# RWKV-7 chunk scan: 64x64 products per head in diagonal tiles, instead of 128x128 block-diagonal pairs

**Profile.** One profiled execution on the slowest core, in us unless ns is written; L12 is line 12 of the kernel. 1 busy time (PEld: TensorE's weight loads), 2 busy tenths in 40 slices (PEclk: granted clock), 3 DMA queues, 4 the chain that ended last, 5 costly groups with the idle time before them and its releaser, 6 DMA issues.

```text
span 1974.5 us, 27849 instructions; the slowest of 8 cores (1942.1 to 1974.5 us)
## 1 busy us (share of the span) xinstructions
PE 1683.9 (85%) x11068; PEld 1369.6 (69%) x11068; DVE 1061.0 (54%) x2645; ACT 407.2 (21%) x1063; POOL 454.7 (23%) x382
## 2 busy tenths in 40 slices
PE   3878849988888759999999999999979896829986
PEld 1834539988858538999999999999967644213332
DVE  1943384555425886666666666665237534283333
ACT  3422432222305311111111111111034310210000
POOL 0600012321106111222222222222015103006552
PEclk8985669999888767999999999999989896858998
DMA  9664000000144554999999999999762301609994
GB/s 284 212 193 152 0 0 1 2 1 1 41 173 182 203 200 153 319 326 325 323 325 320 324 320 330 323 312 330 263 249 96 132 39 43 255 23 315 311 305 158
DMA packets 58899, 388.29 MB, mean 197 GB/s; under 512 B 8445, under 2 KB 9214, under 8 KB 43666
## 3 DMA queue, kind: packets, MB, share of 16 engines
q1 hardware_dynamic: 20018, 244.67, 35.8%
q0 software_dynamic: 38752, 141.83, 23.0%
HBM read 385.90 MB, written 0.57 MB: 196 GB/s over the span
## 4 chain that ended last, share of the span: by engine, by line
PE 64%; DVE 16%; DMA 12%; ACT 4%; issue 2%; POOL 1%; SPq 0%; another core or an unknown queue 0%; DVEq 0%; ACTq 0%; POOLq 0%
PE psum L1037 14%; PE psum L1048 14%; PE psum L852 7%; DMA ring<-in_stream 5%; DMA ring<-in_u_rows,shared 5%; PE psum L681 3%; PE psum L1014 3%; DMA arena<-in_v_rows,shared 2%; PE psum L1294 2%; PE psum L689 2%; PE psum L1166 2%; PE psum L1237 1%; PE psum L1286 1%; PE psum L638 1%; DVE arena L1899 1%
## 5 line engine op out<-in xcount | busy, mean ns | idle before, releaser
L1037 PE MATMUL psum<-hT,ring 128*128 128x176 f32 x2048 | 357.4, 319 | 1.7 <-DMA ring<-in_stream 1.0
L1048 PE MATMUL psum<-shared,ring 128*128 128x176 f32 x2048 | 338.4, 315 | 3.3 <-DVE shared L1838 3.3
L1037 PEld LDWEIGHTS psum<-hT,ring 128*128 128x128 f32 x2048 | 315.3, 192 | 3.1 <-DMA ring<-in_stream 2.2
L1048 PEld LDWEIGHTS psum<-shared,ring 128*128 128x128 f32 x2048 | 313.2, 191 | 3.6 <-DVE shared L1838 3.6
L1802 DVE TENSOR_REDUCE arena<-psum 128x128 f32<-128x384 f32 x154 | 85.9, 558 | 187.4 <-PE psum L1014 165.0
L571 POOL DMA_INDIRECT arena<-in_u_rows,shared x80 | 76.1, 952 | 350.7 <-DVE arena L1810 349.8
L2012 DVE SCALAR_TENSOR_TENSOR arena<-ring,psum 128x1024 f32<-128x1024 f32 x52 | 63.5, 1221 | 112.5 <-DMA ring<-in_u_rows,shared 91.7
L2338 ACT ACTIVATE shared<-psum 128x176 f32<-128x176 f32 x128 | 40.5, 317 | 401.6 <-PE psum L1037 401.6
L852 PE MATMUL psum<-arena 128*128 128x128 f32 (+1 forms) x640 | 86.3, 290 | 34.2 <-DVE arena L1556 31.6
L571 POOL DMA_INDIRECT arena<-in_v_rows,shared x80 | 75.1, 939 | 167.2 <-DVE shared L1818 140.6
L638 PE MATMUL psum<-ring,condB 128*32 128x512 f32 x384 | 63.5, 807 | 51.5 <-DMA ring<-in_stream 46.5
(11 more groups left out here) (480 smaller groups left out, 2654.8 us busy)
## 6 DMA issues: line engine op xcount, KB each, us to landing
ring<-in_stream SPq DMA_DIRECT2D x114, 2048.0 KB
ring<-in_dft SPq DMA_DIRECT2D x1, 2048.0 KB
arena<-in_u_rows,shared POOLq DMA_INDIRECT x80
arena<-in_v_rows,shared POOLq DMA_INDIRECT x80
arena<-in_filter POOLq DMA_DIRECT2D x1, 1216.0 KB, 10.0
x<-in_x SPq DMA_DIRECT2D x1, 1024.0 KB, 20.7
shared<-in_masks SPq DMA_DIRECT2D x1, 1024.0 KB
arena<-in_window POOLq DMA_DIRECT2D x1, 1024.0 KB, 17.5
```

The source lines that it names most:

```text
L1037: ins = mm(psum[:, HBANK[n % 2], 0:DENSE], u[:, k * P:(k + 1) * P], hT[:, k, 0:DENSE], start=k == 0, stop=k == KD - 1)
L1048: ins = mm(psum[:, c // 2, DENSE * (c % 2):DENSE * (c % 2 + 1)], v[:, c * P:(c + 1) * P], gw[:, n % 2, :], start=n == 0 and c % 2 == 0, st ...
```

**Starting point.**

- time, median of 3 runs: 2024.32 us (1960.22 to 2065.36)
- span of the profiled execution: 1974.5 us on its slowest core, core 1 (others 1942.1 to 1961.9)
- TensorE busy: 1683.9 us (85%), 11,068 records
- VectorE, ScalarE, GpSimd busy: 1061.0, 407.2 and 454.7 us
- chain that ended last: TensorE 64%, VectorE 16%, DMA 12%, ScalarE 4%, issue 2%
- mean granted clock of TensorE: 0.883 on core 1; 0.893 as median of either die
- stretch 400 to 460 us (in the scan): TensorE busy 54.1 us of 60, clock 1.00, DMA 0
- stretch 522 to 555 us (after it): TensorE busy 26.2 us of 33, clock 0.53, DMA 57%

**Reference program.**

```python
def rwkv7_scan(r, w, k, v, a, b, s0, reverse):
    def step(s, inp):
        r_t, w_t, k_t, v_t, a_t, b_t = inp
        sa = jnp.einsum('bhvk,bhk->bhv', s, a_t)
        s = s * w_t[:, :, None, :] + sa[..., None] * b_t[:, :, None, :] + v_t[..., None] * k_t[:, :, None, :]
        return s, jnp.einsum('bhvk,bhk->bhv', s, r_t)
...
    y = ys[0] + ys[1]
    mean = jnp.mean(y, axis=-1, keepdims=True)
    var = jnp.mean(jnp.square(y - mean), axis=-1, keepdims=True)
    yn = ((y - mean) * lax.rsqrt(var + LNX_EPS)).reshape(B, L, RW_DIM) * lnx_g + lnx_b
    gate = jax.nn.sigmoid(gd) @ g2
    rw_out = ((yn + (bonus[0] + bonus[1]).reshape(B, L, RW_DIM)) * gate).astype(h.dtype)
```

**Modification.** Each head has a 64x64 product of its own. `by_head` issues, for each pair of heads, one product on partitions 0 to 63 (output on partitions 0 to 63) and one on 64 to 127, so that the two use the diagonal tiles of the array. The block-diagonal copies `ex`, `zexp` and `bexp` are gone with the engine work that filled and zeroed them; operands are read from `tilde`, `rkv`, `bonus_w` and `yc` directly. Transients are 256 columns instead of 512, both directions fit in `arena`, and `ring` is not scratch any more: the two `scratch` jobs are removed. The transposes of k and b become products with the stacked identity.

```diff
-JOB_COUNTS = [[("mod0", 4), ("in", 5), ("small", 1), ("mod0a", 1), ("mod0b", 3), ("mod0c", 2), ("mod0d", 2), ("scratch", 2), ("out", 2),
+JOB_COUNTS = [[("mod0", 4), ("in", 5), ("small", 1), ("mod0a", 1), ("mod0b", 3), ("mod0c", 2), ("mod0d", 2), ("out", 2),
...
         tr0 = 17920
-        flat = ring[:, 1:3, :].rearrange("p s n -> p (s n)")
-        assert [SLOT_OF[j] for j in SCRATCH] == [1, 2]
-
-        def transients(base, sa):
-            m = [base[:, 2560 + 512 * n:3072 + 512 * n] for n in range(10)]
-            return [base[:, 0:2560].rearrange("p (n m c) -> p n m c", n=5, m=PAIRS)] + m + [
-                base[:, 7680:7936], base[:, 7936:8192], sa]
-        scan_mem = [transients(arena[:, tr0:tr0 + 8192], area(tr0 + 8192, 256)), transients(flat, area(3072, 256))]
+        SCAN_TILES = 13
+        scan_mem = [[area(tr0 + PAIRS * CH * (SCAN_TILES * d + n), PAIRS * CH) for n in range(SCAN_TILES)]
+                    for d in range(2)]
...
+        HALF = [slice(0, CH), slice(CH, P)]
...
             def block_masks(stage, i):
                 for lev, d in [(lev, d) for lev in range(1, 6) for d in range(2)]:
-                    ex, NT, NTm, Tm, TT, Pm, KT, RkT, RbT, ktok, btok, Vt, Xt, SA = scan_mem[d]
+                    NT, NTm, Tm, TT, Pm, KT, RkT, RbT, ktok, btok, Vt, Xt, SA = scan_mem[d]
...
-                    m = masks[:, lev + 6 * d, :].unsqueeze(1).to_broadcast([P, PAIRS, P])
+                    m = masks[:, lev + 6 * d, :].unsqueeze(1).to_broadcast([P, PAIRS, CH])
                     nc.gpsimd.tensor_tensor(blocks(NTm), blocks(NT), m, ALU.mult).then_inc(s("ntm_ready%d" % d), 1)
 
-            for n in range(2):
-                bank_full(pool, "mod0d", row_group("mod0d", n))
-            nc.gpsimd.memset(scan_mem[1][0], 0.0).then_inc(s("scan_zeroed1"), 1)
             pool.wait_ge(s("dir_done"), 1)
-            nc.gpsimd.memset(scan_mem[0][0], 0.0).then_inc(s("scan_zeroed0"), 1)
             nc.gpsimd.memset(y, 0.0).then_inc(s("y_zeroed"), 1)
...
+            def by_head(b, m, terms):
+
+                for n, (lhsT, rhs) in enumerate(terms):
+                    for h in HALF:
+                        ins = mm(b[h, m * CH:(m + 1) * CH], lhsT[h], rhs[h], start=n == 0, stop=n == len(terms) - 1)
+                return ins
+
+            def scan_item(stage, i, d, base, chunk):
+                NT, NTm, Tm, TT, Pm, KT, RkT, RbT, ktok, btok, Vt, Xt, SA = scan_mem[d]
+                cs = slice(chunk * CH, (chunk + 1) * CH)
+                r_, a_, b_, k_ = (tilde[:, 4 * d + n, :, cs] for n in range(4))
+                v_ = rkv[:, 8:12, cs]
                 S = ST[:, d]
-                def pairs(g, lhsT, rhs, n=P):
+                def pairs(g, *terms):
                     b = bank_free(pe, stage, sg(d, g), i)
                     for m in range(PAIRS):
-                        ins = mm(b[:, m * n:(m + 1) * n], lhsT(m), rhs(m), start=True, stop=True)
+                        ins = by_head(b, m, [(lhsT(m), rhs(m)) for lhsT, rhs in terms])
                     full(ins, sg(d, g))
-                def sl(ap, n=P):
-                    return lambda m: ap[:, m * n:(m + 1) * n]
+                def sl(ap):
+                    return lambda m: ap[:, m * CH:(m + 1) * CH]
...
-                pe.wait_ge(s("expanded%d" % d), i * 5 + (5 * base + 5))
-                pairs(0, pr(a_), pr(b_))
-                pairs(1, pr(b_), pr(a_))
-                pairs(2, pr(k_), pr(a_))
-                pairs(3, pr(k_), pr(r_))
-                pairs(4, pr(b_), pr(r_))
-                b = bank_free(pe, stage, sg(d, 5), i)
-                for m in range(PAIRS):
-                    ins = nc.tensor.transpose(b[:, m * P:(m + 1) * P], k_[:, m, :], ident[:])
-                full(ins, sg(d, 5))
-                b = bank_free(pe, stage, sg(d, 6), i)
-                for m in range(PAIRS):
-                    ins = nc.tensor.transpose(b[:, m * P:(m + 1) * P], b_[:, m, :], ident[:])
-                full(ins, sg(d, 6))
-                pairs(7, pr(v_), lambda m: stacked[:], CH)
+                def same(m):
+                    return stacked[:]
+                pairs(0, (pr(a_), pr(b_)))
+                pairs(1, (pr(b_), pr(a_)))
+                pairs(2, (pr(k_), pr(a_)))
+                pairs(3, (pr(k_), pr(r_)))
+                pairs(4, (pr(b_), pr(r_)))
+                pairs(5, (pr(k_), same))
+                pairs(6, (pr(b_), same))
+                pairs(7, (pr(v_), same))
...
-                    pairs(g, sl(NTm), sl(Tm))
+                    pairs(g, (sl(NTm), sl(Tm)))
...
-                        pairs(g + 1, sl(TT), sl(Pm))
-                        pairs(g + 2, sl(Pm), sl(TT))
+                        pairs(g + 1, (sl(TT), sl(Pm)))
+                        pairs(g + 2, (sl(Pm), sl(TT)))
                     else:
-                        pairs(g + 1, sl(Pm), sl(TT))
+                        pairs(g + 1, (sl(Pm), sl(TT)))
...
-                b = bank_free(pe, stage, sg(d, 22), i)
-                for m in range(PAIRS):
-                    o = b[:, m * CH:(m + 1) * CH]
-                    mm(o, a_[:, m, :], S[:, m, :], start=True, stop=False)
-                    ins = mm(o, KT[:, m * P:(m + 1) * P], Vt[:, m * CH:(m + 1) * CH], start=False, stop=True)
-                full(ins, sg(d, 22))
+                pairs(22, (pr(a_), pr(S)), (sl(KT), sl(Vt)))
                 yield
                 pe.wait_ge(s("t_ready%d" % d), i * 6 + (6 * base + 6))
                 copied(pe, stage, sg(d, 22), i)
-                pairs(23, sl(TT), sl(Xt, CH), CH)
+                pairs(23, (sl(TT), sl(Xt)))
                 yield
                 copied(pe, stage, sg(d, 23), i)
                 for g in range(3, 7):
                     copied(pe, stage, sg(d, g), i)
-                b = bank_free(pe, stage, sg(d, 24), i)
-                for m in range(PAIRS):
-                    o = b[:, m * CH:(m + 1) * CH]
-                    mm(o, r_[:, m, :], S[:, m, :], start=True, stop=False)
-                    mm(o, RkT[:, m * P:(m + 1) * P], Vt[:, m * CH:(m + 1) * CH], start=False, stop=False)
-                    ins = mm(o, RbT[:, m * P:(m + 1) * P], SA[:, m * CH:(m + 1) * CH], start=False, stop=True)
-                full(ins, sg(d, 24))
-                b = bank_free(pe, stage, sg(d, 25), i)
-                for m in range(PAIRS):
-                    o = b[:, m * CH:(m + 1) * CH]
-                    mm(o, ktok[:, m * P:(m + 1) * P], Vt[:, m * CH:(m + 1) * CH], start=True, stop=False)
-                    ins = mm(o, btok[:, m * P:(m + 1) * P], SA[:, m * CH:(m + 1) * CH], start=False, stop=True)
-                full(ins, sg(d, 25))
+                pairs(24, (pr(r_), pr(S)), (sl(RkT), sl(Vt)), (sl(RbT), sl(SA)))
+                pairs(25, (sl(ktok), sl(Vt)), (sl(btok), sl(SA)))
...
             b = bank_free(pe, "coef", 6)
-            for n in range(PAIRS * NCH):
-                pe.wait_ge(s("bonus_exp"), n + 1)
-                ins = mm(b[:, n:n + 1], bexp[:, n % 2, :], ones[:, 0:1], start=True, stop=True)
-                if n < PAIRS * NCH - 1:
-                    ins.then_inc(s("bonus_mm"), 1)
+            pe.wait_ge(s("bonus_ready"), 1)
+            for m in range(PAIRS):
+                for c in range(NCH):
+                    for h in HALF:
+                        ins = mm(b[h, m * NCH + c:m * NCH + c + 1], bonus_w[h, m, c * CH:(c + 1) * CH], ones[h, 0:1],
+                                 start=True, stop=True)
             full(ins, 6)
-            for part, name in enumerate(("vexp_ready", "yexp_ready")):
-                for c in range(NCH):
-                    pe.wait_ge(s(name), c + 1)
-                    b = bank_free(pe, "yT", NCH * part + c)
-                    for m in range(PAIRS):
-                        ins = mm(b[:, m * CH:(m + 1) * CH], zexp[:, c % 2, m, :], stacked[:], start=True, stop=True)
-                        if (part, c, m) == (0, 0, 0):
-                            hand_back(ins, len(SCRATCH))
-                    full(ins, NCH * part + c)
+            for c in range(NCH):
+                b = bank_free(pe, "yT", c)
+                for m in range(PAIRS):
+                    ins = by_head(b, m, [(rkv[:, 8 + m, c * CH:(c + 1) * CH], stacked[:])])
+                full(ins, c)
+            for c in range(NCH):
+                pe.wait_ge(s("y_ready"), c + 1)
+                b = bank_free(pe, "yT", NCH + c)
+                for m in range(PAIRS):
+                    ins = by_head(b, m, [(yc[:, c, m, :], stacked[:])])
+                full(ins, NCH + c)
...
             for d in range(2):
-                dve.wait_ge(s("scan_zeroed%d" % d), 1)
                 tell(dve, V.tensor_copy(stat[:, 62:63], ones[:, 0:1]), "state_ready%d" % d, 1)
 
             def scan_item(stage, i, d, base, chunk):
-                ex, NT, NTm, Tm, TT, Pm, KT, RkT, RbT, ktok, btok, Vt, Xt, SA = scan_mem[d]
+                NT, NTm, Tm, TT, Pm, KT, RkT, RbT, ktok, btok, Vt, Xt, SA = scan_mem[d]
```

(118 more changed lines are left out.)

**Outcome.** Run time went down by 6.4%.

The kernel after took 1,839.4 us as the median of four runs (1,834.9 to 1,986.1), the kernel before 1,992.3 us (1,958.7 to 2,065.4). The ratio is 0.936 (0.932 to 0.941), about 125 us of 1,960; runs in which the cores of one die were granted a lower clock than the others, which either kernel has now and then, are left out of every ratio here.

A forecast was written before the change was run, and what follows sets the result against it. TensorE was taken to bound the scan. Minus 50 us in the scan, 7 for expansion copies and 12 behind the scan made about 68 us less than 1,960: 1,895 us, range 1,840 to 1,955.

The forecast's parts named there:

- the main mechanism: In the scan, two diagonal 64x64 tiles run side by side, so TensorE's work there falls by 65 us.
- TensorE bounds the scan: In the scan, from 280 to 522 us, TensorE's records were taken to fill some 215 of the 242 us.
- the cost of a tile: Scan products as pairs of 64x64 tiles were to cost about 70% of today's: minus 65 us of TensorE.
- the weight load sets the pace: In the scan, the 128x128 weight load was taken to set the 110 to 117 ns between records.
- tiles overlap: Where the kernel already writes 32-column tiles, 384 records of 807 ns fill 63.5 us, nearly five deep.
- the scan outside its levels: Scan estimated at minus 50 us from a level's chain, 3.3 us against 4; expansion copies counted separately at minus 7.
- The narrow operands: Scan copies shrink with their width, from 687 ns on VectorE and 1,370 ns on GpSimd at 512 columns.
- The expansion ahead of each step: The expansion copies ahead of each scan step, 2 us each, go: minus 7 us.
- the tail: After the scan, bonus rounds and v transposes leave the path and VectorE's normalization ends last: minus 12 us.
- The rounds of the bonus: After the scan, ten of the 16 rounds of expand and product, 1.2 us each, leave the path.
- the ring: It can fill during the scan, but later waits follow slots that are freed later: nothing counted.
- The strongest case against: Tiles queue or TensorE gets the lower clock; the scan keeps 240 us, only the tail shrinks: 1,945 us.

**Why the prediction came true in direction and fell short in size.**

The main cause of the measured 125 us is that TensorE's work in the scan costs about half of what it did, in a stage that it bounds. With each scan product issued twice, and all else as in the kernel after, 98 us were given back (0.986 of the kernel before, against 0.936). The forecast was 1,895 us, 68 us less, with 1,840 as its lower end; the kernel took 1,839.4, at the very edge of the range. The direction and the main mechanism came true; the size did not, for the two terms named below.

- That TensorE bounds the scan was right. It was busy 223 of 242 us before, and is busy 114.6 of 127 us after.
- The step that failed in size was the cost of a tile. I assumed 70% of the old cost, without a row for it, since the two passes of a float32 product lie in one tile one behind the other and, as I took it, would not overlap. It came to 52 to 56%: a pair of heads takes four records of 29 to 32.5 ns instead of two of 111 to 117 ns. With the products of the four heads in one tile issued before those of the four in the other, the price of a single tile showed: 58 ns for a record. So a small record alone costs half of the full one, which the doubled count eats up; the gain is the two tiles side by side. Why the small one costs half, by narrower weights or by fewer rows, was not tested; that the weight load sets the pace stays an assumption. That tiles overlap was right, but the row behind it (384 records of 807 ns in 63.5 us, five deep) did not show it by itself: records of the full array, 291 ns each and one every 117 ns, overlap too. The order of issue, the two tiles alternating, matters: in turn they took 40 ns for a record in a level and gave back about 35 us.
- The Trainium skill, "TensorEngine Tiling (Array Packing)", section "Key Properties", says that different tiles can load weights and multiply in parallel; 29 ns against 58 ns agrees. The same page of the Trainium skill, section "Gotcha 1: PSUM Pressure", says that different row tiles cannot access the same PSUM bank simultaneously. Here the two halves write the same bank, on different partitions, and ran at 29 ns for a record; the measurement decides.
- The second term that was mis-sized was the scan outside its levels (a level is one round of doubling, both directions together). The forecast took for a level 4 us of TensorE over a chain of 3.3 us through the other engines, and 50 us for the whole scan. A level came to 3.53 us, of which 0.41 us is TensorE waiting for VectorE's sums, from 5.79 us: 2.26 us on 20 rounds, about 45 us. So the 3.3 us were near, and the 4 us too high by the price of the tiles. The other 60 of the scan's 105 us came from the heads and ends of the steps, which the sum had no term for but the expansion: the head had two VectorE passes on its chain that halved (1.66 to 0.84 us and 0.70 to 0.44 us, once for each direction), 16 groups of products, and the expansion of 2 us.
- The narrow operands had no gain of their own in the sum. They are hidden, nearly, as long as TensorE costs what it did: with the products issued twice the scan took 230.8 us, 10.7 less than before. Once TensorE costs half, their width sets the pace. With the tiles alone in the kernel before, the scan took 188.9 us, with narrow operands as well 137.0. In each level TensorE then stood still for 0.95 us, until VectorE's sum of 0.69 us was done.
- The expansion ahead of each step (7 us) and the tail (12 us) were near: the stretch ahead of the scan became 3.4 us shorter, and the one behind it 15.6 us. The rounds of the bonus were misread, which happened to cost nothing: a pair of rows of 1.2 us holds two of the 16 products, and all 16 with their expansions stood behind the scan and took 11.7 us, where I had counted ten at 1.2 us. The transposes of y, 7.10 us before and 3.90 now, had no term. What is left of the tail ends with the normalization on VectorE, as forecast.
- Nothing was counted for the ring (the slots into which weights are loaded, now free during the scan), and it was nothing: held until the small loads behind the scan had landed, it made 0.937 of the kernel before, the kernel after beside it 0.935. The wait of 10 us for a weight job behind the output product stayed, since that job goes into a slot which this product frees, as forecast.
- The strongest case against, that tiles queue or that the small products bring the lower clock, did not come in the kernel after: the granted clock in its scan was 0.99, TensorE having been busy for 90% of it. It came in part where the products were in tiles and the operands still wide: there TensorE stood still for 2.5 us at the head of a step, was granted 0.50 after it, and had 0.90 over the scan. In this comparison the narrow operands, with no expansion ahead of a step, also kept the clock up.

**What to carry to other kernels.**

A float32 product of block-diagonal operands, two heads in one of 128x128, can be split into diagonal 64x64 tiles; issued alternately they took half the time. Look next at the chain through the other engines, since it is their width that decides how much of the half arrives; here the tiles alone made 53 us of the scan's 105, and narrow operands alone 11. And when a buffer is freed, look at what its early refill shares the DMA with: here a transfer of 64 KB on the critical path took 14.5 us instead of 3.0 beside 4 MB that nobody needed yet, though the kernel's time did not resolve the loss.

**What the hardware showed that was not expected.**

- One 64x64 tile alone took 58 ns for a record with 64 moving columns, two alternating 29 ns, and the full 128x128 array 111 ns, all at the full granted clock of 1.0 (the level of 2.4 GHz).
- Two diagonal tiles that write the same PSUM bank on different partitions did not hold each other up: 29 ns for a record with both at work, 58 ns with one.
- Issued in runs of four products for each tile, the records still overlapped at the seams: 40 ns for a record in a level.
- After 2.5 us without work at the head of a step, TensorE was granted 0.50 for 3.4 us, and a group of 80 records took 4.09 us instead of 2.50.
- A 64 KB load of GpSimd's queue, 3.0 us with no weights on their way, took 14.5 us beside 2 MB loads of SyncE's queue. The Trainium skill, "DMA: Bandwidth & Descriptors", section "Queues, rings and completion order", says that each DMA engine takes turns between the queues with work, packet by packet; that a load is slowed in company agrees with the 14.5 us, and how the turns fell was not looked at.
